# Trunk kernel of four hybrid layers: loads of the next super tile's first x moved ahead of loads that wait for the last gate

**Profiler page.** The page is one execution under the profiler, slowest core; times in us unless marked ns, Lnnn a source line. Parts: engine busy times, 40 slices in busy tenths (PEclk is TensorE's granted clock), DMA queues, the critical chain, the costliest instruction groups (busy, mean ns, idle before and its releaser), DMA issues.

```text
span 2988.8 us, 56221 instructions; the slowest of 8 cores (2980.6 to 2988.8 us)
## 1 busy us (share of the span) xinstructions
PE 2879.4 (96%) x18308; PEld 1574.1 (53%) x18308; DVE 1305.0 (44%) x2691; ACT 1156.9 (39%) x2198; POOL 1227.9 (41%) x1298
## 2 busy tenths in 40 slices
PE   6999999998799999999999999999999999999999
PEld 3566676655355555555555555555555555555554
DVE  3524525444353255235424532662364246425633
ACT  4335335342352254236324523532352254226321
POOL 2542643424164326425431733444264327333542
PEclk9999999999899999999999999999999999999999
DMA  9555656869957444634644444954454463535442
GB/s 179 107 99 92 114 104 112 148 123 153 207 106 145 81 81 75 122 70 89 117 83 82 78 82 88 214 123 80 73 94 96 83 102 64 108 71 98 82 93 64
DMA packets 76137, 312.70 MB, mean 105 GB/s; under 512 B 17616, under 2 KB 32976, under 8 KB 46544
## 3 DMA queue, kind: packets, MB, share of 16 engines
q0 software_dynamic: 45024, 263.34, 49.7%
q1 hardware_dynamic: 30832, 45.76, 5.2%
HBM read 561.11 MB, written 19.15 MB: 194 GB/s over the span
## 4 chain that ended last, share of the span: by engine, by line
PE 89%; ACT 3%; issue 2%; DMA 2%; DVE 2%; POOL 1%; SPq 0%; ACTq 0%; DVEq 0%; POOLq 0%
PE ps L855 54%; PE ps L1025 13%; PE ps L1038 8%; PE ps L993 4%; PE ps L957 4%; PE ps L916 1%; PE ps L947 1%; PE ps L866 1%; PE ps L892 1%; DMA WMT<-wspt 1%; DMA xT<-xp 1%; PE ps L1004 1%; PE ps L940 1%; ACT tmp L1052 0%; PE ps L881 0%
## 5 line engine op out<-in xcount | busy, mean ns | idle before, releaser
L855 PE MATMUL ps<-xnT,ring 128*128 128x384 bf16 (+5 forms) x9888 | 1882.8, 337 | 38.3 <-DVE MBR L1353 12.7
L855 PEld LDWEIGHTS ps<-xnT,ring 128*128 128x128 bf16 x9888 | 926.2, 98 | 808.7 <-issue 106.8
L1361 DVE SCALAR_TENSOR_TENSOR tmp<-tmp,ps 128x384 f32<-128x384 f32 (+3 forms) x552 | 321.4, 583 | 839.0 <-ACT tmp L1170 570.2
L1170 ACT ACTIVATE tmp<-ps,BGH 128x384 f32<-128x384 f32 (+3 forms) x552 | 334.3, 606 | 826.1 <-PE ps L855 814.7
L1499 POOL TENSOR_TENSOR tmp<-tmp 128x384 f32<-128x384 f32 (+3 forms) x184 | 193.1, 1049 | 521.7 <-DVE tmp L1361 521.6
L1441 POOL TENSOR_TENSOR bt<-PAB,BIAS 128x512 bf16<-128x512 f32 x288 | 358.3, 1269 | 81.5 <-ACT PAB L1113 80.8
L1387 POOL DMA_DIRECT2D ring<-wp x240 | 135.8, 566 | 622.8 <-PE ps L1038 253.2
L1025 PE MATMUL ps<-PAB,ring 128*128 128x384 bf16 (+3 forms) x1472 | 316.4, 337 | 1.8 <-DVE tmp L1188 1.4
L1038 PE MATMUL ps<-MBR,ring 128*128 128x384 bf16 (+3 forms) x1472 | 281.9, 341 | 2.7 <-POOL MBR L1499 2.7
L1499 POOL TENSOR_TENSOR MBR<-tmp 128x384 bf16<-128x384 f32 (+3 forms) x184 | 194.1, 1055 | 199.8 <-DVE tmp L1361 197.7
L1052 ACT ACTIVATE tmp<-ps 128x512 f32<-128x512 f32 (+3 forms) x200 | 99.5, 498 | 336.0 <-PE ps L855 329.4
(11 more groups left out here) (111 smaller groups left out, 2267.1 us busy)
## 6 DMA issues: line engine op xcount, KB each, us to landing
ring<-wp POOLq DMA_DIRECT2D x132, 1024.0 KB, 8.7
ring<-wp POOLq DMA_DIRECT2D x96, 1152.0 KB, 9.0
xT<-xp SPq DMA_DIRECT2D x24, 256.0 KB, 10.1
ring<-wp POOLq DMA_DIRECT2D x12, 512.0 KB, 5.2
yp<-tmp SPq DMA_DIRECT2D x16, 256.0 KB, 3.9
sko<-ck SPq DMA_DIRECT2D x4, 960.0 KB, 16.9
svo<-cv SPq DMA_DIRECT2D x4, 960.0 KB, 21.7
xT<-xp SPq DMA_DIRECT2D x16, 192.0 KB, 16.9
```

The lines of the kernel that those rows point to most:

```text
L855: mm = pe.matmul(out, w[:, k, c0:c0 + nc_], xnT[:, k, cols], start=(k == 0), stop=(k == NCH - 1))
L1170: act.activation(TMPS[tg.index][:, 0:tl.n], PSB[psg.index][:, 0:tl.n], AF.Tanh, bias=BGH[:, bcol:bcol + 1], scale=0.5).then_inc(up("tgh", ...
L1361: dve.scalar_tensor_tensor(tg[:, 0:n], tg[:, 0:n], 1.0, PSB[it["psa"].index][:, 0:n], op0=ALU.add, op1=ALU.mult).then_inc(up("tg", key), 1)
```

**Starting point.**

| | before |
|---|---|
| time, median of 3 runs | 2996.31 us (2992.16 to 3016.12) |
| time of the profiled execution | 2990.39 us |
| its span, on core 7, the slowest | 2988.8 us (others from 2980.6) |
| TensorE matmul (PE) busy | 2879.4 us, 96% |
| VectorE (DVE), ScalarE (ACT), GpSimd (POOL) busy | 44%, 39%, 41% |
| chain that ended last | PE 89%, ACT 3%, issue 2%, DMA 2%, DVE 2% |
| loads `xT<-xp` of 256 KB | 24, 10.1 us from issue to landing in the median |

**Computes.**

```python
def _merge(x, y_a, y_b, y_c, z_a, z_b, z_c, gates, p):
    a = jnp.einsum("bte,ed->btd", jax.nn.silu(z_a) * y_a, p["w_out_a"])
    b = jnp.einsum("bte,ed->btd", jax.nn.silu(z_b) * y_b, p["w_out_b"])
    c = jnp.einsum("bte,ed->btd", jax.nn.silu(z_c) * y_c, p["w_out_c"])
    m = gates[:, :, 0] * a + gates[:, :, 1] * b + gates[:, :, 2] * c
    return x + jnp.einsum("btd,de->bte", m, p["w_o"])

def reference(x_prompt, x_sample, ...):
    ...
    for l in range(DEPTH):
        ...
        q, k, v, z_a, gate_b, conv_in, z_b, u, v_c, z_c, gates = _mixer_inputs(yp, p)
        ...
        yp = _merge(yp, y_a, gate_b * conv_out, y_c, z_a, z_b, z_c, gates, p)
```

**Patch.** The call that issues the tile 1 loads into `PAB` ("AB") moves behind the loop that issues the loads of a tile which the last layer no longer works on. Only the first of the two turns between super tiles has such a tile (tile 0), so there the loads `xT<-xp`, which wait for that tile's last norm, come ahead of the loads `PAB<-xp`, which wait for the last gate. The loads themselves, and the squares, sums and products, stay as they were.

```diff
@@ -605,14 +605,17 @@
             turning = at_end and si + 1 < len(STS)
             if turning:
                 homes = {tl.t: "AB" if tl.t == 1 else "X" for tl in full}
-                load_home(si + 1, tiles_of(si + 1)[1], "AB", None)
                 for tl in full:
                     if tl.t not in [tk.t for tk in tiles]:
                         for c in range(NCH):
                             load_next(tl, c, ("xn", (si, l, tl.t, NCH - 1)))
                         follow(si + 1, 0, tiles_of(si + 1)[tl.t], lambda c: 1 + c // 2)
                         homes[tl.t] = None
-                    elif homes[tl.t] == "X":
+                load_home(si + 1, tiles_of(si + 1)[1], "AB", None)
+                for tl in full:
+                    if homes[tl.t] is None:
+                        continue
+                    if homes[tl.t] == "X":
                         follow(si + 1, 0, tiles_of(si + 1)[tl.t], lambda c: 1 + c // 2, "X")
                     else:
                         late = max(8 * len(tiles) - 7, 6)
```

**Estimate beforehand.** TensorE was taken to bound the kernel, standing still at the turn to the second super tile. Terms 15.4 + 3 - 2, about 16 us gained, gave 2980 us, 8 times in 10 between 2971 and 2992.

**After the run.** About level: a run takes 0.26% less time than it did.

| | before | after |
|---|---|---|
| time, median of all 16 runs | 2995.19 us | 2985.02 us |
| ratio to before, with 95% interval | | 0.9974 (0.9962 to 0.9985) |
| span of the profiled execution | 2988.8 us (core 7) | 2982.9 us (core 2) |
| TensorE matmul busy | 2879.4 us, 96% | 2863.9 us, 96% |

The kernel became faster by 0.26%, which is 7.8 us of 2995.19 (4.5 to 11.4 by the interval); the medians lie 10.2 us apart.

What follows compares the result with a forecast made beforehand.

Steps and rivals of the forecast that it cites:

- the likeliest case: Whole kernel: 2980 us, from a gain of about 16 us at the turn to the second super tile.
- 15.4 us for the pause: Turn to second super tile: TensorE's whole wait for tile 0's squares, held by late x loads, goes; 15.4 us gained.
- 3 us for slow matmuls: After the pause at that turn: matmuls slowed by a granted clock of 0.81 speed up; estimated 3 us gained.
- 2 us taken back for the loads of tile 1: Same turn: tile 1's squares come some 18 us sooner and may meet their loads; estimated 2 us lost.
- The way to the slower side: At 720 to 765 us: early loads delay gate weights, TensorE loses more than 18 us, 3002 us; no separate chance given.

**Why the prediction was right in direction and twice too large in size.**

The time lies in the range (2985.02 us, range 2971 to 2992), but the likeliest case, 2980 us and a gain of 16 us, was about double the 7.8 us that the ratio gives, and three times the 5.1 us that the turn to the second super tile gave in the traces. Of the forecast's three terms (15.4 us for the pause, 3 us for slow matmuls, 2 us taken back for the loads of tile 1) two came as forecast and the third was wrong by 12 us; that the time still fell inside a range 21 us wide is owed to the width of the range.

What was right: before the change, at the turn to the second super tile, TensorE stood still for 15.4 us, because the loads of tile 0's x were issued behind loads that had to wait for the last gate. Issued early, at 640.86 us of the trace, they cost TensorE nothing that shows, though the DMA engines went from 0.64 to 0.88 of their time from 650 to 690, and the pause of 15.4 us went. The way to the slower side, weights pushed back into the gates, didn't happen: TensorE was busy for 45.00 of 45 us there, as before. The 3 us for slow matmuls came too: tile 0's sums and the rest of the output projection, which stood behind the pause, took 11.5 us before the change and 8.2 us after it.

The step that failed is the term for the loads of tile 1's x, which wait for the last gate: 2 us were taken back for them, because the squares of tile 1's norm, which read them, come 18 us sooner. From the end of the output projection to the next layer's first projection, the stretch in which the sums of these squares wait for the loads, TensorE took 17.0 us after the change and 3.2 us before it, so the term measured 13.8 us, of which 13.4 us are waits for the loads. The 2 us were not worked out from a row, and supposed that the loads would land as they had before, when they took 18.1 us. But while they ran, TensorE's pause had kept it from finishing the output projection, and so from releasing two weight fetches of 1 MB each. With the pause gone these two fetches came at 775.88 and 782.37 us instead of 793.93 and 801.64 us, in the midst of the loads, and the loads took 28.8 us. Since the sums of tile 1 stand ahead of tile 0's projections in TensorE's order, it waited for them.

This main cause was isolated: with only those two fetches held back until after tile 0's query projections, the loads took 16.8 us, the sums waited 1.6 us, and the kernel took 0.9946 of the time before (0.9930 to 0.9962), about 16 us less, the size that was forecast for the change alone. The stretch from the output projection to the first projection then took 4.2 us, 1.1 us more than before the change, so 2 us was a fair term for loads that land as before. The same hold without the early loads left the kernel where it was (2987.43 and 2987.76 us beside 2987.97), with a pause of 15.3 us. With tile 1's x loaded early too, into a free buffer, the ratio was 0.9939.

TensorE was slow behind the second pause too: from 790 to 805 us, the granted clock was 0.81 before the change and 0.60 after it. That took back none of the 3 us, as from the first projection to tile 1's value projection TensorE took 16.5 us after the change and 16.8 us before it. With the fetches held, the clock from 762 to 805 was 0.92, against 0.76 both before and after the change.

The Trainium skill, page "DMA: Bandwidth & Descriptors", section "Queues, rings and completion order", says that each DMA engine goes round the queues it has work for, packet by packet. The trace agrees that the two queues share the engines while both have work: the queue of x and y had 36.6% of them where the weights took 64.4%, before the change, and 21.8% where they took 79.1%, after it. Turns of one packet each are not shown: 1501 packets of the one queue went beside 660 of the other.

**What to carry to other kernels.**

When a wait is taken away, ask what it was holding back: transfers that the freed engine now releases sooner may meet others that were quick only while the engine stood still, and much of the gain is lost at the next wait. Measure the landing time of the next transfer in line, and treat it as valid only for the traffic it was measured in. Where a prefetch has slack, as these weights had (held back by 16 us and more, they kept TensorE waiting nowhere), let it wait for the load that is needed at once. Moving the consumer back instead, tile 1's squares and sums behind tile 0's projections, gave a ratio of 0.9980, as other waits took the place of the first.

**What the runs showed of the hardware.**

The rates in the profile count the weights at the size they have on chip. The page after has 312.70 MB of DMA packets, but 561.11 MB read from HBM; the software queue's 263.34 MB are bf16 made from f32 in HBM, and twice that is 526.7 MB. This fits with DMA engines that were busy all the time in the gates at 171 GB/s, and with early loads that took longer than the 10 to 12 us that such rates gave: 14.4 us in the median to land.

Loads of x and weight fetches that run side by side slow each other. At the turn, the loads of tile 1's x went from 18.1 to 28.8 us, 60% longer, with two more fetches of 1 MB among them; the three fetches there took 13.9 us in the median, and the one fetch beside these loads before the change 15.8 us. Beside the early loads it was the fetches that grew: three of 1 MB, issued from 641.9 to 658.3 us, took 12.8 us in the median, and their like before the change, with no load of x beside them, 8.4 us. TensorE didn't wait for those.
